# Twelve weight subtractions of the convolution stage: from VectorE to GpSimd

## Chip, cores and metric

The kernel runs on one core of one Trainium2 chip. The metric is the device time of one execution, in microseconds (us): the median of several runs, 2775.04 us before the change. Engines are named as in the profile: PE (TensorE), PEld (its weight loads), DVE (VectorE), ACT (ScalarE), POOL (GpSimd, Pool in the text), SP (SyncE, which here only issues transfers). Each engine works through its own instructions in order; semaphores join them.

## What is computed

One inference step of a two-layer decoder trunk, for a prompt of 512 tokens and 8 sequences of 4 new tokens, 544 columns in all, with a model width of 1024. Layer 0 has one combined input projection, whose columns are split into sliding-window attention (q, k, v) and a Mamba-2 mixer (z, xBC, dt):

```python
proj = h @ w_in
q, k, v = proj[..., :o1], proj[..., o1:o2], proj[..., o2:o3]
z, xbc, dt_raw = proj[..., o3:o4], proj[..., o4:o5], proj[..., o5:]
xpad = jnp.concatenate([conv_state.astype(xbc.dtype), xbc], axis=1)
conv = conv_b
for j in range(CONV_W):                       # CONV_W = 4
    conv = conv + xpad[:, j:j + t_len] * conv_w[j]
xbc_c = jax.nn.silu(conv)
```

xBC has 3072 channels. After it come the chunked scan over xBC and dt, an output projection, an MLP, layer 1 (dilated attention and an MLP) and a final norm. All data are fp32.

## The kernel before

**Split matmuls.** PE multiplies in the fp32r format. To keep the accuracy of fp32, each operand is split into a high part (rounded to fp32r) and a low part (what the rounding left), and three products are added: high x high, low x high, high x low.

**Groups.** Weights come in groups of 1024 x 256 columns, held in SBUF as 128 x 2048. `groups()` numbers them: 0 and 1 are kv_dt, 2 to 13 are xbc (the twelve convolution groups), 14 to 17 are q, then z and the rest. For each group G, SP loads `w_raw` (L639, after the low split of group G-2), ACT writes `w_hi` (L936, after the load and after PE has finished group G-2), and DVE subtracts, `w_lo = w_raw - w_hi` (L1378). All three have two buffers. PE (`group`, L2117) waits for `w_lo`, then multiplies two chunks of 128 columns, 48 matmuls of 272 columns each, into two PSUM buffers `gp`; a chunk waits until the chunk before the last is drained.

**The convolution stage.** In turn G, DVE (L1450 to L1483) first runs `split`, which makes the low part of group G+1, and then for each of the two chunks: drains `gp` into `cin` while scaling by `rstd` (L1459, L1461, L1463), makes the first tap into `cacc` (L1471) and adds three taps (L1474, `cacc = cin * w + cacc`), and then takes one small step of the softplus of dt (L1423 to L1448; at chunk 6 it holds a reciprocal of 544 columns). L1471 waits for a small copy of ACT into `cin` (L978). ACT (L965 to L999) first makes the high part of group G+1, then for each chunk copies the convolution state (L978) and the tails (L984, L987) and applies SiLU (L993, L995).

**Pool.** Its program (L2635) waits for DVE's drain of the k chunk, issues two DMAs, waits for `rows_out` (DVE's copies of `v_row0` and `kv_new0`, L1414 and L1415, which follow the low split of group 2 on DVE and the transposes L2146 to L2148 of PE), issues 19 more DMAs (L2641 to L2647), and then enters the loop of the scan (L2649), whose first wait is for data that are there only after the convolution stage. During the convolution stage Pool has no work.

The steps of the prediction touch L1378, L1414, L1459 to L1474, L936, L978, L2134 and L2641 to L2649.

Of the kernel before, what the change touches and what calls it, by code (L numbers as in the profile page):

```python
# [15 lines left out]
F32 = mybir.dt.float32  # L16
F32R = mybir.dt.float32r
ACT = mybir.ActivationFunctionType
ALU = mybir.AluOpType
# [67 lines left out]
def groups():  # L87

    order = [("kv_dt", 2), ("xbc", 12), ("q", 4), ("z", 8)]
    order += [("out0_0", 4), ("out0_1", 4), ("out0_2", 4), ("mlp0", 32)]  # L90
    order += [("odd", 40), ("mlp1", 32)]
    first, at = {}, 0
    for name, n in order:
        first[name] = at
        at += n
    return first, dict(order), at


G0, NG, G_END = groups()
# [64 lines left out]
def n_inter(T):  # L164

    return sum(0 < c < 4 for g, c in SSD[:T])
# [72 lines left out]
def build(nc, a, o, scratch):  # L239

    ctx = ExitStack()
    with ctx:
        def sem(name):
            return ctx.enter_context(nc.semaphore(name))

        def at(name, offset, shape, dt=F32):
            return nc.alloc_sbuf_tensor_at(name=name, shape=shape, dtype=dt, offset=offset)
# [11 lines left out]
        w_raw = at("w_raw", pos, [P, 2, KC, GW]); pos += 2 * KC * GW * 4  # L259
        w_hi = at("w_hi", pos, [P, 2, KC, GW], F32R); pos += 2 * KC * GW * 4  # L260
        w_lo = at("w_lo", pos, [P, 2, KC, GW], F32R); pos += 2 * KC * GW * 4
# [12 lines left out]
        xbc = at("xbc", pos, [P, XC, R]); pos += XC * ROW  # L274
# [14 lines left out]
        q = A0  # L289
# [5 lines left out]
        q = B0  # L295
# [12 lines left out]
        q = S0 + ROW  # L308
# [6 lines left out]
        q = S0 + 4 * ROW  # L315
# [10 lines left out]
        q = A0  # L326
# [7 lines left out]
        q = A0  # L334
        f_bc = over_a("f_bc", [P, 2, 3, R])
        q = B0
# [16 lines left out]
        q = A0 + 6 * ROW  # L353
# [5 lines left out]
        q = B0  # L359
# [9 lines left out]
        q = U0  # L369
# [16 lines left out]
        q = S0  # L386
# [4 lines left out]
        q = S0 + ROW  # L391
# [3 lines left out]
        q = S0 + 2 * ROW  # L395
# [5 lines left out]
        q = pos  # L401
# [18 lines left out]
        w_hi_done = sem("w_hi_done")  # L420
        w_lo_done = sem("w_lo_done")
# [939 lines left out]
        def _(dve):  # L1361
# [7 lines left out]
            def split(ph, it, s):  # L1369

                G, s1 = G0[ph] + s, (s + 1) % 2
                dve.wait_ge(w_hi_done, it * 2 + (G + 2))
                if isinstance(it, int) and G0["q"] <= it * 2 + G + 1 < G0["z"]:
                    nc.vector.scalar_tensor_tensor(out=w_lo[:, s1], in0=w_raw[:, s1], scalar=HEAD_DIM ** -0.5,
                                                   in1=w_hi[:, s1].bitcast(F32), op0=ALU.mult,
                                                   op1=ALU.subtract).then_inc(w_lo_done, 1)
                    return
                nc.vector.tensor_tensor(w_lo[:, s1], w_raw[:, s1], w_hi[:, s1].bitcast(F32),  # L1378
                                        ALU.subtract).then_inc(w_lo_done, 1)
# [25 lines left out]

            E_ = G0["kv_dt"]
            split("kv_dt", 0, 0)
            for c in range(2):
                dve.wait_ge(mm_done, 2 * E_ + c + 1)
                nc.vector.tensor_tensor(stage[:, c].rearrange("p (h n) -> p h n", h=2), gp[:, c, :, 0:HALF],  # L1410
                                        rstd[:].rearrange("p (h n) -> p h n", h=2), ALU.mult).then_inc(drained, 1)
            split("kv_dt", 0, 1)
            dve.wait_ge(v_turned, 1)
            nc.vector.tensor_copy(v_row0[:], mp[:, 2, :].rearrange("p (t f) -> p t f", t=4)).then_inc(rows_out, 1)  # L1414
# [35 lines left out]
            def body(it, last):  # L1450
                for s in range(2):
                    split("xbc", it, s)
                    for c in range(2):
                        n = 2 * s + c
# [323 lines left out]
            for g in range(4):  # L1778
                G = G0["out0_0"] + g
# [855 lines left out]
        def _(pool):  # L2635
# [10 lines left out]

            pool.dma_start(scratch["vn0"], kv_new0[:, 1]).then_inc(out_done, 16)  # L2647

            for T, (g, c) in enumerate(SSD):  # L2649
                w = P if c < 4 else NS  # L2650
                pool.wait_ge(heads_in[T % 3], 16 * (T // 3 + 1))
                if c == 4:
                    if g == 0:
                        nc.gpsimd.memset(c_msk[:], 0.0).then_inc(c_msk_zero, 1)
                        pool.wait_ge(c_msk_zero, 1)
                    else:
                        pool.wait_ge(c_h_mm, g)
                    nc.gpsimd.tensor_copy(c_msk[:].rearrange("p (b k) -> p b k", b=NB)[:, :, 0:NT],
                                          xbc[:, 20 + g, SEQ:R].rearrange("p (b t) -> p b t", t=NT)).then_inc(c_msk_done, 1)
                elif c:  # L2660
                    pool.wait_ge(ea_done, n_inter(T + 1))
                neg = (c_at["neg"] if c < 4 else c_at["neg_s"]).rearrange("p (o k) -> p o k", o=1)
                nc.gpsimd.tensor_tensor(decay[0:w, T % 3, :, 0:w], decay[0:w, T % 3, :, 0:w], neg.to_broadcast([w, 8, w]),
                                        ALU.add).then_inc(masked, 1)
                if 0 < c < 4:
                    nc.gpsimd.tensor_tensor(c_exp[:, T % 2, :, 0:w], c_exp[:, T % 2, :, 0:w],
                                            xbc[:, 20 + g:21 + g, c * P:c * P + w].to_broadcast([P, 8, w]),
                                            ALU.mult).then_inc(c_exp_done, 1)
# [195 lines left out]
```

## Time and profile before

| | |
|---|---|
| median of 3 runs | 2775.04 us (2771.96 to 2777.78) |
| profiled execution, its own time | 2782.28 us |
| span of its records | 2780.6 us |
| busy: PE, DVE, ACT, POOL | 2455.1, 1368.6, 725.5, 389.9 us |
| mean granted TensorE clock | 0.916 |

The span runs from the first to the last instruction of one execution that the hardware profiler took. A row of the timeline gives the start in us, the duration in us, the engine and line, the operation with output and inputs, and in brackets the idle time ahead of it and what ended it. A group of rows that a view merges carries a count (x3). The granted clock is the share of full speed that PE was given.

### The profile page before, as it was taken

To read this page: it belongs to the slowest core of one execution; us is meant where nothing else is said; L and a number is where in the kernel's file an instruction comes from. 1 tells how busy PE (TensorE), PEld (TensorE's weight loads), DVE (VectorE), ACT (ScalarE), POOL (GpSimd) and SP (SyncE) were. 2 spreads that over 40 slices of the span, in tenths; PEclk is the share of its full clock that TensorE was granted. 3 is DMA by queue.
4 is the path that set the end of the run, shared out by engine and by line. 5 is a ranking of instruction groups with operands and counts; after the bars stand their busy time and mean duration, and the time that the engine had idled before them with its cause. 6 is when DMAs were issued, how large, how long until landed. Compare 5 with 4: busy or idle time off the path is not lost.

```text
span 2780.6 us, 43294 instructions
## 1 busy us (share of the span) xinstructions
PE 2455.1 (88%) x17994; PEld 2306.3 (83%) x17994; DVE 1368.6 (49%) x1874; ACT 725.5 (26%) x1466; POOL 389.9 (14%) x224
## 2 busy tenths in 40 slices
PE   5998998856559999999998998998899897899997
PEld 4986666645348999999997998998898797899997
DVE  4785776523247453344555354445535512533444
ACT  3332232212225222222312322322222221311221
POOL 1000332200000000000044134034214401000000
PEclk9998999967769999999999998999999956999999
DMA  4226766551232268777568477377556613578775
GB/s 143 64 86 217 257 235 234 188 209 56 35 127 93 85 227 272 256 256 262 205 218 265 156 229 234 107 231 224 185 162 232 219 62 106 197 257 271 265 262 183
DMA packets 295607, 526.07 MB, mean 189 GB/s; under 512 B 29184, under 2 KB 265072, under 8 KB 291488
## 3 DMA queue, kind: packets, MB, share of 16 engines
q1 hardware_dynamic: 284176, 331.71, 37.9%
q10 hardware_dynamic: 5888, 177.91, 17.5%
q0 software_dynamic: 5408, 14.56, 1.4%
q8 instruction: 95, 1.56, 0.2%
q14 instruction: 40, 0.33, 0.0%
HBM read 490.40 MB, written 210.91 MB: 252 GB/s over the span
## 4 chain that ended last, share of the span: by engine, by line
PE 68%; DVE 10%; DMA 10%; issue 4%; ACT 3%; POOL 3%; SPq 1%; DVEq 0%; ACTq 0%; POOLq 0%
PE gp L2134 34%; PE gp L2615 10%; DMA uk<-in_dil_k 6%; PE gp L2275 5%; PE mp L2573 4%; POOL uq L2719 3%; DVE cacc L1474 2%; PE mp L2505 2%; PE gp L2332 1%; DMA at_v<-tmp_v 1%; PE mp L2475 1%; DVE sc_t L1997 1%; PE mp L2230 1%; DMA tmp_stats_s<-sm_ms 1%; DVE hs_t L1598 1%
## 5 line engine op out<-in xcount | busy, mean ns | idle before, releaser
L2134 PE MATMUL gp<-a_hi,w_hi 128*128 128x272 f32 x1584 | 332.0, 291 | 12.0 <-DVE cin L1463 10.9
L2134 PE MATMUL gp<-a_lo,w_hi 128*128 128x272 f32 x1584 | 330.4, 290 | 0.0
L2134 PE MATMUL gp<-a_hi,w_lo 128*128 128x272 f32 x1584 | 329.0, 289 | 0.0
L2134 PE MATMUL gp<-b_hi,w_hi 128*128 128x272 f32 x1280 | 268.8, 291 | 31.7 <-DVE b_lo L1760 31.7
L2719 POOL TENSOR_TENSOR uq<-uq,uk 128x1024 f32<-128x1024 f32 x96 | 240.9, 2513 | 335.2 <-DMA uk<-in_dil_k 335.0
L2615 PE MATMUL gp<-a_hi,w_hi 128*128 128x272 f32 x1152 | 273.0, 319 | 0.1
L2134 PE MATMUL gp<-b_lo,w_hi 128*128 128x272 f32 x1280 | 267.1, 290 | 0.0
L2134 PE MATMUL gp<-b_hi,w_lo 128*128 128x272 f32 x1280 | 266.0, 290 | 0.0
L2134 PEld LDWEIGHTS gp<-a_hi,w_hi 128*128 128x128 f32 x1584 | 252.1, 190 | 14.9 <-DVE cin L1463 12.7
L2134 PEld LDWEIGHTS gp<-a_hi,w_lo 128*128 128x128 f32 x1584 | 251.5, 190 | 0.0
L2134 PEld LDWEIGHTS gp<-a_lo,w_hi 128*128 128x128 f32 x1584 | 249.8, 191 | 0.0
L2615 PE MATMUL gp<-a_hi,w_lo 128*128 128x272 f32 x1152 | 245.2, 295 | 0.0
L2615 PE MATMUL gp<-a_lo,w_hi 128*128 128x272 f32 x1152 | 244.5, 295 | 0.0
L2134 PEld LDWEIGHTS gp<-b_hi,w_hi 128*128 128x128 f32 x1280 | 203.4, 190 | 34.3 <-issue 27.2
L1997 DVE TENSOR_REDUCE sc_t<-uq 128x16 f32<-128x1024 f32 x96 | 116.6, 1218 | 191.5 <-POOL uq L2719 191.5
L2134 PEld LDWEIGHTS gp<-b_hi,w_lo 128*128 128x128 f32 x1280 | 203.3, 191 | 0.0
L2134 PEld LDWEIGHTS gp<-b_lo,w_hi 128*128 128x128 f32 x1280 | 202.0, 191 | 0.0
L2615 PEld LDWEIGHTS gp<-a_hi,w_hi 128*128 128x128 f32 x1152 | 185.2, 198 | 4.5 <-issue 2.6
L2615 PEld LDWEIGHTS gp<-a_hi,w_lo 128*128 128x128 f32 x1152 | 188.0, 196 | 0.0
L2615 PEld LDWEIGHTS gp<-a_lo,w_hi 128*128 128x128 f32 x1152 | 187.5, 196 | 0.0
L1225 ACT ACTIVATE w_hi<-w_raw 128x2048 fp32r<-128x2048 f32 x63 | 120.2, 1908 | 230.3 <-PE gp L2134 230.3
L1860 DVE TENSOR_TENSOR w_lo<-w_raw,w_hi 128x2048 fp32r<-128x2048 f32 x62 | 142.1, 2292 | 66.7 <-ACT w_hi L1225 66.3
(348 smaller groups left out, 3981.4 us busy)
## 6 DMA issues: line engine op xcount, KB each, us to landing
out_dil_ks<-in_dil_k ACTq DMA_DIRECT2D x32, 2044.0 KB
out_dil_vs<-in_dil_v ACTq DMA_DIRECT2D x32, 2044.0 KB
uq<-tmp_rows SPq DMA_DIRECT2D x96, 512.0 KB, 4.8
w_raw<-in_odd_w_in SPq DMA_DIRECT2D x36, 1024.0 KB, 8.2
w_raw<-in_w_up SPq DMA_DIRECT2D x32, 1024.0 KB, 7.7
w_raw<-in_w_down SPq DMA_DIRECT2D x32, 1024.0 KB, 8.0
uk<-in_dil_k SPq DMA_DIRECT2D x64, 512.0 KB, 6.2
vr<-in_dil_v SPq DMA_DIRECT2D x64, 512.0 KB, 5.0
```

What stands on the lines that cost most here:

```text
L1225: nc.scalar.activation(w_hi[:, s1], w_raw[:, s1], ACT.Copy, scale=scale).then_inc(w_hi_done, 1)
L1474: ins = nc.vector.scalar_tensor_tensor(out=cacc[:, c, 0:COUT], in0=cin[:, c, j:j + COUT], scalar=wb[:, 0, j:j + 1], in1=cacc[:, c, 0:COUT] ...
L1598: st.link(nc.vector.tensor_tensor(hs_t[:, b], hs_t[:, b], cols(eas[:, b, 8 * g:8 * g + 8], P), ALU.mult))
L1860: nc.vector.tensor_tensor(w_lo[:, s1], w_raw[:, s1], w_hi[:, s1].bitcast(F32), ALU.subtract).then_inc(w_lo_done, 1)
L1997: nc.vector.tensor_reduce(sc_t[:, g].rearrange("p (h n) -> p h n", n=NS)[:, :, b * NT:(b + 1) * NT].rearrange("p h t -> p t h"), uq[:, n % ...
L2134: m = nc.tensor.matmul(gp[:, c, h, 0:HALF], w[:, sl, k, c * P:(c + 1) * P], x[:, k, h * HALF:(h + 1) * HALF], start=n < 2, stop=n >= 46)
L2230: m = nc.tensor.matmul(mp[0:NS, 3, :], c_msk[:, NS * b:NS * b + NS], hs_t[:, b].rearrange("p h e -> p (h e)"), start=(b == 0), stop=(b == ...
L2275: m = nc.tensor.matmul(gp[:, c, h, 0:HALF], w[:, G % 2, part, c * P:(c + 1) * P], x[:, part, h * HALF:(h + 1) * HALF], start=part == 0 and ...
L2505: m = nc.tensor.matmul(out, pt1[:, j], v[:, at, f], start=(n == 0), stop=(n == len(rows) - 1))
L2573: m = nc.tensor.matmul(out[:, :, t:t + 1], vr[L % 3][:, t, f], pt[:, g, hs, b * NT + t:b * NT + t + 1], start=False, stop=(g == 2), skip_g ...
L2615: m = nc.tensor.matmul(gp[:, gc, h, 0:HALF], w[:, k, n * P:(n + 1) * P], x[:, k, h * HALF:(h + 1) * HALF], start=k == 0 and j == 0, stop=k ...
L2719: nc.gpsimd.tensor_tensor(uq[:, n % 2], uq[:, n % 2], k, ALU.mult).then_inc(item_mul, 1)
```

## The change

DVE's `split` returns at once for groups 2 to 13; it waits neither for the high part nor for anything else there. Pool makes the twelve low parts in a loop, after its DMA issues and ahead of the scan's loop. Before DVE makes the low part of group 14, it waits until `w_lo_done` has reached 14, so that the count keeps its order.

```diff
             def split(ph, it, s):
 
                 G, s1 = G0[ph] + s, (s + 1) % 2
+                if isinstance(it, int) and G0["xbc"] <= it * 2 + G + 1 < G0["q"]:
+                    return
                 dve.wait_ge(w_hi_done, it * 2 + (G + 2))
+                if isinstance(it, int) and it * 2 + G + 1 == G0["q"]:
+                    dve.wait_ge(w_lo_done, G0["q"])
                 if isinstance(it, int) and G0["q"] <= it * 2 + G + 1 < G0["z"]:
...
             pool.dma_start(scratch["vn0"], kv_new0[:, 1]).then_inc(out_done, 16)
 
+            for G in range(G0["xbc"], G0["q"]):
+                pool.wait_ge(w_hi_done, G + 1)
+                nc.gpsimd.tensor_tensor(w_lo[:, G % 2], w_raw[:, G % 2], w_hi[:, G % 2].bitcast(F32),
+                                        ALU.subtract).then_inc(w_lo_done, 1)
+
             for T, (g, c) in enumerate(SSD):
```

## Rows read from the trace of the kernel before

**Rows 1.** The page, part 1: busy time, share of the span, instructions

```profile
PE 2455.1 (88%) x17994; PEld 2306.3 (83%) x17994; DVE 1368.6 (49%) x1874; ACT 725.5 (26%) x1466; POOL 389.9 (14%) x224
```

**Rows 2.** The chain that ended last, 140 to 226 us, shares by line

```profile
by line: DVE cacc L1474 31.8%; issue 21.6%; PE gp L2134 11.4%; ACT w_hi L936 10.5%; DVE cacc L1471 8.2%; DVE cin L1459 4.6%; DVE cin L1461 3.9%; DVE dt_w L1440 2.5%; ACT xbc L995 2.0%; DVE cin L1463 1.3%; ACT xbc L993 1.0%; ACT tails L984 0
```

**Rows 3.** Waits, 71 to 230 us: us in total, times, longest us

```profile
DVE w_lo L1378 <- ACT w_hi L936: 22.4, 10, 2.6
...
PE gp L2134 <- DVE cin L1463: 10.9, 8, 2.6
```

**Rows 4.** Timeline of DVE: reciprocal, one turn of the stage, the last taps

```profile
109.85 3.54 DVE L1433 RECIPROCAL dt_w<-dt_w 32x544 f32<-32x544 f32 x1
...
161.14 2.29 DVE L1378 TENSOR_TENSOR w_lo<-w_raw,w_hi 128x2048 fp32r<-128x2048 f32 x1 [2.08 <-ACT w_hi L936]
163.35 0.43 DVE L1459 TENSOR_TENSOR cin<-gp,rstd 128x272 f32<-128x272 f32 x1
...
164.23 0.58 DVE L1471 TENSOR_SCALAR cacc<-cin,conv_wb 128x568 f32<-128x568 f32 x1
...
168.00 0.44 DVE L1459 TENSOR_TENSOR cin<-gp,rstd 128x272 f32<-128x272 f32 x1
...
171.93 0.71 DVE L1440 SCALAR_TENSOR_TENSOR dt_w<-dt_w 32x544 f32<-32x544 f32 x1
174.70 2.29 DVE L1378 TENSOR_TENSOR w_lo<-w_raw,w_hi 128x2048 fp32r<-128x2048 f32 x1 [2.07 <-ACT w_hi L936]
...
222.91 2.50 DVE L1474 SCALAR_TENSOR_TENSOR cacc<-cin,conv_wb,cacc 128x568 f32<-128x568 f32 x3
```

**Rows 5.** Timeline of ACT in the same turn

```profile
172.71 1.90 ACT L936 ACTIVATE w_hi<-w_raw 128x2048 fp32r<-128x2048 f32 x1
174.51 0.21 ACT L978 ACTIVATE cin<-cst 128x24 f32<-128x24 f32 x1
```

**Rows 6.** Timeline of PE, DVE and Pool at the stage's start

```profile
52.38 0.27 PE L2148 MATMUL mp<-ident,stage 128*32 128x128 f32 x1
...
55.21 0.68 DVE L1414 COPY v_row<-mp 128x512 f32<-128x512 f32 x1
...
56.51 0.77 POOL L2641 DMA_DIRECT2D tmp_v<-v_row  x1 [3.16 <-DVE kv_new L1415]
...
58.52 0.41 PE L2134 MATMUL gp<-a_hi,w_hi 128*128 128x272 f32 x2
...
64.73 0.44 DVE L1459 TENSOR_TENSOR cin<-gp,rstd 128x272 f32<-128x272 f32 x1 [1.71 <-PE gp L2134]
...
65.77 0.53 POOL L2647 DMA_DIRECT2D tmp_vn<-kv_new  x1
...
70.74 0.44 DVE L1459 TENSOR_TENSOR cin<-gp,rstd 128x272 f32<-128x272 f32 x1 [2.01 <-PE gp L2134]
```

**Rows 7.** Pool's subtractions and products by line: ns min/median/max, first and last start, forms

```profile
L2719 POOL TENSOR_TENSOR uq<-uq,uk x96: 2338/2380/4466, 1402.6 to 2206.4; 128x1024 f32<-128x1024 f32 x96
...
L2663 POOL TENSOR_TENSOR decay<-decay,consts x20: 716/2518/3437, 254.0 to 542.6; 128x1024 f32<-128x1024 f32 x16, 32x256 f32<-32x256 f32 x4
```

**Rows 8.** DVE and Pool at the same time (timeline); L1554 by line, ns min/median/max

```profile
1402.55 4.66 DVE L1904 SCALAR_TENSOR_TENSOR w_lo<-w_raw,w_hi 128x2048 fp32r<-128x2048 f32 x1 [1.28 <-ACT w_hi L1251]
1402.65 6.82 POOL L2719 TENSOR_TENSOR uq<-uq,uk 128x1024 f32<-128x1024 f32 x2
...
L1554 DVE TENSOR_SCALAR b_msk<-b_row,bmask x32: 271/277/2402, 259.8 to 487.0; 96x128 fp32r<-96x128 f32 x32
```

**Rows 9.** PE after idle time (timeline); last, a window: length, busy by engine, clock

```profile
36.04 0.82 PE L2134 MATMUL gp<-a_hi,w_hi 128*128 128x272 f32 x2 [1.10 <-DVE w_lo L1398]
...
41.65 0.54 PE L2134 MATMUL gp<-a_hi,w_hi 128*128 128x272 f32 x2
...
123.16 0.52 PE L2134 MATMUL gp<-a_hi,w_hi 128*128 128x272 f32 x2 [2.56 <-DVE cin L1463]
...
123.16:129.36 6.20, 6.20 (x37) 6.20 (x38) 5.95 (x11) 1.50 (x7) 0.00 (x0) 0.72 0.54 169
```

## The prediction

> **What bounds the kernel now.** TensorE (PE) is busy 88% of the span [rows 1], but that is an average; the change lies in the convolution stage alone, from about 58 to 225 us, so I read that stage. The chain of waits inside it [rows 2] belongs mainly to DVE (the four-tap sums at L1474), then to ACT's high split (L936); PE holds 11%. The waits of the stage [rows 3] say the same: DVE waited for ACT's high split before ten of its low splits, 22.4 us in all, and PE waited eight times for DVE to drain a PSUM buffer, 10.9 us. So DVE and ACT turn in a ring and PE follows.
>
> One turn of that ring is to be read on DVE [rows 4]: low split at 161.14, drain of chunk 0 (163.35), its taps from 164.23, a softplus step, drain of chunk 1 (168.00), its taps, a softplus step (171.93), the wait for ACT, and the next low split at 174.70. A turn is 13.56 us. ACT's part [rows 5]: the taps end near 172.0, then SiLU, then the high split from 172.71 to 174.61. PE needs less for a group: it gives DVE a chunk at 64.73 and the next at 70.74 [rows 6], 6.01 us each, 12.02 for two. What comes after the stage (the dt columns, the scan) starts from DVE's last taps, so a shift of those shifts the end.
>
> **The change part by part.** All of it is summed against the profiled execution (2782.3 us, span 2780.6), which is 7.2 us above the median of 2775.0; I add the difference to the median.
>
> *Removed from DVE:* twelve low splits of 2.29 us, and their waits for ACT. *Added to Pool:* the same twelve, after Pool's 19 DMA issues that follow DVE's v_row and kv_new copies, and ahead of its scan loop. *Added wait:* DVE's split of group 14 waits for Pool's last one; Pool is done with that about half a turn earlier, so it costs nothing. SP's weight loads wait for the low split as before; a later split makes them later, but a load has more than a group's time before its high split, so also nothing. The scan's Pool work starts only when the stage is over: nothing.
>
> *Price of one split on Pool.* No Pool row has 128x2048. The nearest rows [rows 7]: 128x1024 takes 2380 ns (median), the shortest form, 32x256, 716. That is (2380-716)/768 = 2.17 ns an element, so 2380 + 1024 x 2.17 = 4.6 us. Ends: 4.5 (with the minimum of 2338) and 4.76 (twice 2380). I take 4.6, the line through measured sizes. The Trainium skill, "GPSIMD Engine Reference", section "Elementwise — side-by-side cycle accounting", gives 4497 ns for an fp32 add of this very width; by it the sum below would be about 1.1 us smaller. No row here shows it.
>
> *Term 1, the first group.* Now DVE makes group 2's low split just before its v_row copy at 55.21, and PE starts group 2 without a pause at 58.52 [rows 6]. In the new kernel Pool first issues its DMAs. These come earlier, because DVE copies v_row as soon as PE's transposes end (52.38 + 0.27 = 52.65, with 0.1 of latency 52.75), 2.46 us before 55.21. Pool's first of them moves from 56.51 to 54.05 and the last ends at 65.77 + 0.53 - 2.46 = 63.84. The high split of group 2 is long done. So Pool subtracts from 63.9 to 68.5, and PE starts at 68.55: 10.0 us late. Nothing covers this; PE has no other work there. Ends: 9.9 and 10.2.
>
> *Term 2, the clock after that pause.* At the kernel's start PE ran the same matmuls at half pace from 36.04 to 41.65, 12 pairs in 5.61 us [rows 9], where full pace is 6.01/24 = 0.25 a pair, so 2.6 us were lost. After an idle time of 2.56 us the granted clock of the next chunk was 0.72 in the mean, part of it at the lower of the two levels, 1.2 GHz. Ends: 0 and 2.6. I take 2, since this idle time (10 us) is nearer to the start's. Groups 2 and 3 run at PE's pace, so it counts.
>
> *Term 3, ten turns.* Groups 2 and 3 are split while DVE is idle. For groups 4 to 13 Pool starts right after ACT's high split, when DVE has drained the next chunk 0 and wants its taps. Those taps read two SBUF tensors. Where a DVE instruction with two SBUF inputs met a Pool one [rows 8], the DVE one took 4.66 us instead of 2.29, which is 2.28 plus Pool's 2.38, and two Pool ones took 6.82 instead of 4.76: one waits for the whole other. The one-input TENSOR_SCALAR does it too: 277 ns in the median, 2402 beside Pool. So DVE's taps of chunk 0 wait until Pool ends. In the turn [rows 4] the low split (161.14 to 163.35, 2.21) goes, and the drain of chunk 0 (163.35 to 164.23, 0.88) hides under ACT and Pool; 4.6 + 0.05 comes in. Net 4.65 - 2.21 - 0.88 = +1.56 a turn, ten times 15.6. The eleventh ring, into group 14, keeps DVE's split and changes by nothing. If the first tap (0.58 of L1471) slips ahead of Pool, as ACT's small copy behind the high split ends at 174.72 against 174.61 [rows 5], Pool starts as much later and fewer taps remain: no difference. Ends: 10 x 0.86 = 8.6 (Pool 4.5, and L1471 not blocked, 0.6 less) and 10 x 1.72 = 17.2.
>
> PE waits some 3 us before each of those groups, but DVE comes for its chunk 0 only some 8 us after Pool's end (taps 3.0, softplus 0.7, drain 0.9, taps 3.0, softplus 0.7 [rows 4]), and PE delivers after 6.4 (6.01 and 0.3 to 0.4 of latency, estimated).
>
> **Sum:** 10.0 + 2 + 15.6 = +27.6 us; 2775.0 + 27.6 = **2802.6 us**. The ends add to +18.5 and +30.0, that is 2793.5 to 2805.
>
> **The rivals.**
>
> *A, the two engines pass each other (not slower).* If the taps did not wait for Pool, DVE would have some 8 us of work in a group and PE would set the pace, with Pool's split just fitting: from a chunk's end 0.3 + 4.0 (drain, taps) + 2.6 (ACT) + 4.65 = 11.6, under 12.02. The last chunk would end at 68.55 + 2 + 12 x 12.02 = 214.8 and its taps at 219.1. The reciprocal [rows 4], 3.54 and the 0.4 of the step before it, exceeds DVE's slack of 6.0 - 4.0 a chunk by 1.9 and the 0.4 of slack above takes some of it: 1.5 more, 220.6 instead of 225.4 (the last taps of before). That is -4.8 us, 2770.2. It decides if a tap beside Pool's split stays near 0.81 us. For it: Pool's and DVE's waits are not named as such in any view. Against it: all three rows [rows 8]. Chance 0.11; without the clock's 2 us it would be clearly faster.
>
> *B, the clock falls in every turn.* The 3 us of idle time ahead of each group could drop PE to 1.2 GHz for all of chunk 0: at 0.47 instead of 0.25 a pair, 24 pairs take 5.3 us more, of which DVE's lateness covers 8.0 - 6.4 = 1.6. Ten times 3.7 is +37 on top: 2839.6. For it: 2.56 us of idle time brought the clock down once [rows 9]. Against: only for part of a chunk, the mean being 0.72. Chance 0.08; a milder form lies in the range.
>
> *C, Pool is slower where it writes fp32r.* No Pool row has such an output. If it cost as much again, 4.4 us for each of eleven splits, +48: 2851. Chance 0.05.
>
> That the change does nothing is excluded by the source: the first low split stands behind Pool's DMAs.
>
> **How the numbers follow.** Forecast 0.74; A 0.11, B 0.08, C 0.05; 0.02 for anything else. The range reaches past the forecast's own ends (2793.5 to 2805) to mild forms of B above and a partial overlap with Pool below, and leaves out the rest: 2786 to 2816. A measurement of this kernel tells about 0.2% from no change, 5.5 us. Slower by more: forecast, B, C and a part of the rest, 0.88. Within: most of A, 0.08. Faster: the part of A without the clock's loss, 0.04.
>
> **What would show it.** Right: Pool's first subtraction ends near 68.5 and PE's gap before group 2 is near 10 us; Pool's splits last 4.6 us alone; in each later group one of L1471 or the first L1474 takes several us instead of 0.58 or 0.81; the turn at softplus steps is about 15.1 us instead of 13.56; DVE's last taps of the stage end near 253; the later stages keep their lengths. Wrong: L1471 and L1474 keep their times while Pool works (A); 0.50 in PE's clock through each chunk 0 and DVE waiting for PE at L1459 (B); splits of 9 us (C); or a scan stage that gives back part of the shift.

## The result, and the profile after

| | before | after |
|---|---|---|
| median of 4 runs each, taken together | 2776.41 us | 2811.71 us |
| lowest and highest | 2771.96, 2788.15 | 2805.16, 2817.85 |
| profiled execution, its span | 2782.28, 2780.6 us | 2807.23, 2805.6 us |
| mean granted TensorE clock | 0.916 | 0.911 |

The ratio is 1.0114, with a 95% interval of 1.008 to 1.0147: slower by 22 to 41 us, 31.7 us in the middle (2776.41 x 0.0114); the two medians, of four runs each, lie 35.3 us apart. The two profiled executions differ by 25.0 us, inside that interval. The prediction was +27.6 us, 2802.6.

New lines push the numbers of the code down by a few: DVE's low splits are L1378 and L1382 now, its drains L1463 to L1467, the first tap L1475, the other taps L1478, the softplus step quoted here L1444, PE's matmuls L2138, Pool's new subtraction L2655.

Part 1 of the page of after: busy time, share, instructions.

```profile
PE 2462.3 (88%) x17994; PEld 2313.9 (82%) x17994; DVE 1385.3 (49%) x1862; ACT 724.7 (26%) x1466; POOL 439.7 (16%) x236
```

Against [rows 1], DVE has twelve instructions fewer and yet 16.7 us *more* busy time. Twelve splits of 2.29 us, 27.5 us, have left it, so some 44 us of busy time came in. Most of it is in one line, by line from 57 to 264 us of after (busy us, mean ns, idle time before it):

```profile
L1475 DVE TENSOR_SCALAR cacc<-cin,conv_wb 128x568 f32<-128x568 f32 x24 | 53.2, 2216 | 17.9 <-ACT tails L984 17.5
```

The same 24 taps took 24 x 0.58 = 13.9 us at the duration of [rows 4], so 39 of the 44 us are here. An engine that is busy in this view can be one that stands still inside an instruction.

How far the stage moves the rest is measured between two instructions of DVE: from its copy of dt_raw (58.72 us before, 57.88 after) to its copy dt_t behind the stage (230.76 and 254.94). The length is 172.04 us before and 197.06 after, +25.02. The span grew by 25.0. So all of it lies here, and nothing behind the stage gave any of it back (ahead of the stage this execution is 0.84 us earlier, behind it 0.82 longer). Two windows of equal length behind it, of after and then of before, say so too (columns: stretch, length, busy time and count of PE, PEld, DVE, ACT, POOL, granted clock, DMA share, GB/s):

```profile
255.00:724.00 469.00, 379.52 (x2405) 291.96 (x2405) 249.37 (x381) 114.20 (x322) 84.73 (x41) 0.84 0.57 197
```

```profile
231.00:700.00 469.00, 379.84 (x2406) 291.88 (x2406) 249.21 (x381) 114.66 (x323) 85.17 (x41) 0.84 0.57 197
```

**The start of the stage.** Timeline of after (start, duration, engine and line, operation, idle time ahead and what ended it), and two windows in the columns above:

```profile
53.16 0.77 POOL L2645 DMA_DIRECT2D tmp_v<-v_row  x1 [0.65 <-DVE kv_new L1419]
...
62.46 0.53 POOL L2651 DMA_DIRECT2D tmp_vn<-kv_new  x1
63.09 9.02 POOL L2655 TENSOR_TENSOR w_lo<-w_raw,w_hi 128x2048 fp32r<-128x2048 f32 x2
...
67.84 0.79 PE L2138 MATMUL gp<-a_hi,w_hi 128*128 128x272 f32 x2 [10.00 <-POOL w_lo L2655]
...
76.73 0.44 DVE L1463 TENSOR_TENSOR cin<-gp,rstd 128x272 f32<-128x272 f32 x1 [18.13 <-PE gp L2138]
...
82.73 0.44 DVE L1463 TENSOR_TENSOR cin<-gp,rstd 128x272 f32<-128x272 f32 x1 [2.00 <-PE gp L2138]
...
67.84:73.42 5.58, 5.58 (x25) 5.58 (x25) 0.00 (x0) 0.00 (x0) 4.27 (x1) 0.50 0.62 190
73.42:82.70 9.28, 9.28 (x75) 9.28 (x75) 3.86 (x7) 2.47 (x6) 0.00 (x0) 0.99 0.35 114
```

The high split was done, the DMA issues were not: Pool's first subtraction starts behind the 19th of them, and PE stands for 10.00 us. Then PE works at 0.50, the lower level of 1.2 GHz, for 5.58 us, and at 0.99 again. DVE gets chunk 0 8.89 us after PE's start (76.73 - 67.84), where it was 6.21 before (64.73 - 58.52, [rows 6]): 2.68 us lost.

**One turn**, timeline of DVE and Pool of after (POOL rows stand at the end of this fence):

```profile
178.51 0.44 DVE L1463 TENSOR_TENSOR cin<-gp,rstd 128x272 f32<-128x272 f32 x1
...
180.66 4.70 DVE L1475 TENSOR_SCALAR cacc<-cin,conv_wb 128x568 f32<-128x568 f32 x1 [1.30 <-ACT tails L984]
185.40 2.50 DVE L1478 SCALAR_TENSOR_TENSOR cacc<-cin,conv_wb,cacc 128x568 f32<-128x568 f32 x3
...
189.45 0.58 DVE L1475 TENSOR_SCALAR cacc<-cin,conv_wb 128x568 f32<-128x568 f32 x1
...
195.38 4.75 DVE L1475 TENSOR_SCALAR cacc<-cin,conv_wb 128x568 f32<-128x568 f32 x1 [1.30 <-ACT tails L984]
...
180.52 4.53 POOL L2655 TENSOR_TENSOR w_lo<-w_raw,w_hi 128x2048 fp32r<-128x2048 f32 x1 [10.18 <-ACT w_hi L936]
195.24 4.58 POOL L2655 TENSOR_TENSOR w_lo<-w_raw,w_hi 128x2048 fp32r<-128x2048 f32 x1 [10.19 <-ACT w_hi L936]
```

The turn is 14.72 us (180.52 to 195.24) against 13.56 [rows 4]. The tap of chunk 0 begins 0.14 us behind Pool's subtraction and ends 0.31 us behind its end (185.36 against 185.05); the same tap of chunk 1, with Pool idle, takes 0.58. DVE is as long occupied as Pool, and ACT, which needs both chunks' taps, comes later by that.

By line, Pool's twelve (ns min/median/max, first and last start), and the waits of after from 60 to 235 us (us in total, times, longest):

```profile
L2655 POOL TENSOR_TENSOR w_lo<-w_raw,w_hi x12: 4503/4559/4609, 63.1 to 225.1; 128x2048 fp32r<-128x2048 f32 x12
```

```profile
POOL w_lo L2655 <- ACT w_hi L936: 112.0, 10, 17.3
...
PE gp L2138 <- POOL w_lo L2655: 30.0, 10, 10.0
...
DVE cin L1463 <- PE gp L2138: 21.4, 4, 18.1
```

DVE's wait for ACT's high split [rows 3] is gone; Pool has it now. PE waits ten times for Pool, the first time 10.0 us, then nine times 2.2 us in the mean. Yet DVE waits only four times for PE, 18.1 of the 21.4 us at the start, and 2.00 of the other 3.3 us for group 2's second chunk (82.73 above), as before the change ([rows 6], 70.74). So the nine short waits cost next to nothing.

### The profile page after: what moved, and what is told of

Read it like the earlier page. It is cut to its first block, busy times and chain, and to the rows that moved or that the text cites. A ratio compares the mean times of both kernels' runs of the same rounds, so it can differ in the third digit from the quotient of the medians.

```text
span 2805.6 us, 43291 instructions
## 1 busy us (share of the span) xinstructions
PE 2462.3 (88%) x17994; PEld 2313.9 (82%) x17994; DVE 1385.3 (49%) x1862; ACT 724.7 (26%) x1466; POOL 439.7 (16%) x236
## 3 DMA queue, kind: packets, MB, share of 16 engines
q8 instruction: 95, 1.56, 0.2%
## 4 chain that ended last, share of the span: by engine, by line
PE 68%; DVE 12%; DMA 10%; issue 3%; ACT 3%; POOL 3%; SPq 1%; DVEq 0%; ACTq 0%; POOLq 0%
PE gp L2138 33%; PE gp L2619 10%; DMA uk<-in_dil_k 6%; PE gp L2279 5%; PE mp L2577 4%; POOL uq L2728 2%; DVE cacc L1475 2%; DVE cacc L1478 2%; PE mp L2509 2%; DVE sc_t L2001 1%; PE gp L2336 1%; DMA at_v<-tmp_v 1%; PE mp L2479 1%; PE mp L2234 1%; DMA tmp_stats_s<-sm_ms 1%
## 5 line engine op out<-in xcount | busy, mean ns | idle before, releaser
L2138 PE MATMUL gp<-a_hi,w_hi 128*128 128x272 f32 x1584 | 334.5, 293 | 32.3 <-POOL w_lo L2655 30.0
L2138 PE MATMUL gp<-a_lo,w_hi 128*128 128x272 f32 x1584 | 331.8, 291 | 0.0
L2138 PE MATMUL gp<-a_hi,w_lo 128*128 128x272 f32 x1584 | 331.1, 291 | 0.0
L2138 PE MATMUL gp<-b_hi,w_hi 128*128 128x272 f32 x1280 | 268.6, 291 | 33.5 <-DVE b_lo L1764 33.5
L2138 PEld LDWEIGHTS gp<-a_hi,w_hi 128*128 128x128 f32 x1584 | 253.8, 192 | 35.6 <-issue 31.9
L2138 PE MATMUL gp<-b_lo,w_hi 128*128 128x272 f32 x1280 | 267.1, 290 | 0.0
L2138 PE MATMUL gp<-b_hi,w_lo 128*128 128x272 f32 x1280 | 266.1, 290 | 0.0
L2138 PEld LDWEIGHTS gp<-a_hi,w_lo 128*128 128x128 f32 x1584 | 253.6, 192 | 0.0
L2138 PEld LDWEIGHTS gp<-a_lo,w_hi 128*128 128x128 f32 x1584 | 251.7, 192 | 0.0
L2138 PEld LDWEIGHTS gp<-b_hi,w_hi 128*128 128x128 f32 x1280 | 203.4, 190 | 36.1 <-issue 28.6
L2138 PEld LDWEIGHTS gp<-b_hi,w_lo 128*128 128x128 f32 x1280 | 203.3, 190 | 0.0
L2138 PEld LDWEIGHTS gp<-b_lo,w_hi 128*128 128x128 f32 x1280 | 202.0, 191 | 0.0
```

The source lines that it names most:

```text
L2138: m = nc.tensor.matmul(gp[:, c, h, 0:HALF], w[:, sl, k, c * P:(c + 1) * P], x[:, k, h * HALF:(h + 1) * HALF], start=n < 2, stop=n >= 46)
```

## The experiments

The theory: the cost has two parts that add, a start that Pool's queue delays (with the clock behind it) and ten turns in which DVE's first tap waits for all of Pool's subtraction. The rival for the turns: it is the length of the longer ring (ACT, then a 4.6 us split in place of 2.29, then PE) and not a collision; then PE's wait for `w_lo` would be what counts, and moving the taps' operands would change nothing. Each run is read twice: by its ratio to the kernel before on the same chip, and by the stage's length between the two instructions named above (before: 172.04 us; the difference to it in brackets). "To the scan" is the length from the same start to the scan's first low split on DVE, 192.86 us before.

### One part alone: DVE keeps groups 2 and 3

Pool makes groups 4 to 13. Its added wait for `w_lo_done` keeps that count in order.

```diff
+                if isinstance(it, int) and G0["xbc"] + 2 <= it * 2 + G + 1 < G0["q"]:
+                    return
...
+            for G in range(G0["xbc"] + 2, G0["q"]):
+                pool.wait_ge(w_hi_done, G + 1)
+                pool.wait_ge(w_lo_done, G)
...
```

> DVE makes the low split of groups 2 and 3 again, Pool those of groups 4 to 13. Theory (the loss is a start pause of 10.0 us, 2.65 us of half pace after it, and ten turns that are 1.2 us longer because DVE's first tap waits for Pool's whole split): the pause and the half pace go, the ten turns stay. Last taps of the stage near 237.6 in a trace that starts as that of before (225.4 + 12.2), first tap of chunk 0 still 4.7 us beside Pool, total +12 us against before (ratio 1.0044). Rival 1 (all of the loss is the start): ratio 1.000. Rival 2 (the turns grow because Pool is just slower, the start is absorbed): same time as the changed kernel, +25 to +31 us.

Measured: ratio 1.0041 (1.0022 to 1.006); stage 184.25 us (+12.21), to the scan +12.43. Timeline:

```profile
168.18 4.73 DVE L1475 TENSOR_SCALAR cacc<-cin,conv_wb 128x568 f32<-128x568 f32 x1 [1.30 <-ACT tails L984]
...
168.04 4.56 POOL L2656 TENSOR_TENSOR w_lo<-w_raw,w_hi 128x2048 fp32r<-128x2048 f32 x1 [10.19 <-ACT w_hi L936]
182.78 4.59 POOL L2656 TENSOR_TENSOR w_lo<-w_raw,w_hi 128x2048 fp32r<-128x2048 f32 x1 [10.18 <-ACT w_hi L936]
```

A turn of 14.74 us and the blocked tap, without any pause at the start. The ten turns cost 12.2 us, 1.2 each.

### The other part alone: Pool makes only groups 2 and 3

```diff
+                if isinstance(it, int) and G0["xbc"] <= it * 2 + G + 1 < G0["xbc"] + 2:
+                    return
+                if isinstance(it, int) and it * 2 + G + 1 == G0["xbc"] + 2:
+                    dve.wait_ge(w_lo_done, G0["xbc"] + 2)
...
+            for G in range(G0["xbc"], G0["xbc"] + 2):
...
```

> Pool makes the low split of groups 2 and 3 only, DVE all others. Theory: PE's pause of 10 us before group 2 and 2.6 us of half pace stay, every later turn is as before (13.57 us at softplus steps): +12.6 us (ratio 1.0045). Rival (PE has 1.5 us of slack a turn, so the ring catches up): 0 to +3 us at the stage's end.

Measured: ratio 1.0057 (1.0034 to 1.008); stage 184.39 us (+12.35), to the scan +12.85. Its waits, 60 to 235 us, name the pause again:

```profile
PE gp L2138 <- POOL w_lo L2655: 10.0, 1, 10.0
```

The two parts add: 12.21 + 12.35 = 24.56 us, against 25.02 for both.

### The start mended: Pool subtracts ahead of its DMA issues

All twelve stay on Pool; the first two come ahead of the wait for `rows_out` and the 19 issues.

```diff
+            pool.wait_ge(w_lo_done, 2)
+            for G in range(G0["xbc"], G0["xbc"] + 2):
+                pool.wait_ge(w_hi_done, G + 1)
...
             pool.wait_ge(rows_out, 2)
...
+            for G in range(G0["xbc"] + 2, G0["q"]):
...
```

> The changed kernel, but Pool makes the low split of groups 2 and 3 ahead of its 19 DMA issues instead of behind them. Theory (the start pause is the queue of DMA issues, not Pool's speed): Pool ends group 2 near 57.6, PE has no pause above 0.5 us before group 2 and no half pace, the rest as with DVE making these two: ratio 1.004 to 1.005 against before, 0.993 against the changed kernel. Rival (Pool's 4.6 us for the first group stop PE wherever they stand): a pause of 4 us or more and half pace after it, +17 to +20 us.

Measured: ratio 1.0053 (1.0035 to 1.0072); stage 184.20 us (+12.16), to the scan +12.79. Timeline at the start, and a window behind PE's first matmuls:

```profile
53.26 4.62 POOL L2647 TENSOR_TENSOR w_lo<-w_raw,w_hi 128x2048 fp32r<-128x2048 f32 x1
...
58.32 0.41 PE L2138 MATMUL gp<-a_hi,w_hi 128*128 128x272 f32 x2
...
58.00:64.60 6.60, 6.60 (x55) 6.60 (x55) 0.79 (x2) 2.03 (x2) 4.02 (x1) 1.00 0.51 161
```

PE starts at 58.32 without a pause and at full clock. So it was the place in Pool's queue that cost 12.9 us (25.02 - 12.16), the lower clock included, and not that Pool is slower than DVE: its 4.62 us fit ahead of PE's start here.

### Half of Pool's subtraction

As in the first experiment, but Pool subtracts four of the eight 128-row blocks of a group; the low part of the other four is left as it was.

```diff
+                nc.gpsimd.tensor_tensor(w_lo[:, G % 2, 0:4], w_raw[:, G % 2, 0:4], w_hi[:, G % 2, 0:4].bitcast(F32),
+                                        ALU.subtract).then_inc(w_lo_done, 1)
```

> As the kernel with groups 4 to 13 on Pool, but Pool subtracts only the first half of each (128x1024); the low part of the other four blocks of 128 rows is left as it was. Theory (the first tap waits for Pool's end): Pool 2.4 us, first tap 2.5 instead of 4.7 us, turn at softplus steps 14.7 - 2.2 = 12.5 us, stage end about 9 us earlier than before (225.4 -> 216). Rival (the turn does not hang on Pool's length): turns of 14.7 us.

Measured: stage 162.59 us (-9.45). The one total, 2780.2 us, lies within the spread of the kernel before beside it (2771.3 to 2795.0) and says nothing. Timeline:

```profile
167.37 2.55 DVE L1475 TENSOR_SCALAR cacc<-cin,conv_wb 128x568 f32<-128x568 f32 x1 [1.30 <-ACT tails L984]
...
167.22 2.38 POOL L2656 TENSOR_TENSOR w_lo<-w_raw,w_hi 128x1024 fp32r<-128x1024 f32 x1 [10.18 <-ACT w_hi L936]
```

The tap again ends 0.32 us behind Pool (169.92 against 169.60). Pool's time fell by 2.18 us (4.56 to 2.38), the turn by 2.17 (14.74 to 12.57, 154.65 to 167.22). Between these two sizes Pool's duration enters the turn one for one.

### Taps summed in PSUM

As in the first experiment, and `cacc` is put into a PSUM buffer that is free during the stage, so that L1478 reads one SBUF tensor and one PSUM tensor and L1475 writes PSUM. PE's transposes of dt, which use that buffer next, wait for ACT's last SiLU (`xbc_ready`).

```diff
-        cacc = at("cacc", B0 + 2 * (CIN + 1) * 4, [P, 2, CIN + 1])
+        cacc = mp[:].rearrange("p (c h) n -> p c (h n)", c=2)
...
+                pe.wait_ge(xbc_ready, XC)
```

> As the kernel with groups 4 to 13 on Pool, but DVE's tap sums are kept in PSUM, so that each tap reads one SBUF tensor, and PE's dt transposes wait for the last SiLU. Theory (taps and Pool's split exclude each other because both read SBUF through one side): the taps keep about 0.8 us beside Pool, PE sets the pace with 12.0 us a group, the stage ends 14 to 17 us earlier than before (ratio 0.994 to 0.995). Rival (Pool's length in the ring of ACT, Pool and PE is what costs): turns of 14.7 us as without PSUM, +12 us. If the first tap in PSUM loses its fast form it should take 0.75 instead of 0.58.

Measured: ratio 0.997 (0.995 to 0.999); stage 161.14 us (-10.90), to the scan -14.80. Timeline of one turn, and the chain that ended last, 140 to 200 us (one line, shares by line):

```profile
154.59 0.88 DVE L1475 TENSOR_SCALAR mp<-cin,conv_wb 128x568 f32<-128x568 f32 x1 [0.23 <-ACT tails L984]
155.50 2.52 DVE L1478 SCALAR_TENSOR_TENSOR mp<-cin,conv_wb,mp 128x568 f32<-128x568 f32 x3
157.93 1.70 DVE L1444 SCALAR_TENSOR_TENSOR dt_w<-dt_w 32x544 f32<-32x544 f32 x1
...
154.46 4.60 POOL L2657 TENSOR_TENSOR w_lo<-w_raw,w_hi 128x2048 fp32r<-128x2048 f32 x1 [7.53 <-ACT w_hi L936]
```

```profile
by line: PE gp L2138 93.1%; DVE mp L1478 4.1%; DVE mp L1475 1.5%; issue 0.7%; DVE cin L1465 0.7%; DVE cin L1467 0.2%; DVE cin L1463 0.1%
```

All four taps pass while Pool's 4.60 us last; the softplus step behind them, which reads two SBUF tensors, is stopped until Pool ends (1.70 us instead of 0.71). Pool's split is as long as ever, and the turn falls from 14.74 to 12.12 us, PE's own pace. So the longer ring was not the cause, and the collision was. The total gained less than expected (0.3%, not 0.5 to 0.6%): 14.8 us were won up to the scan's first split, 8.3 us (0.3% of 2779.99) came out in the ratio, with an interval of 2.8 to 13.9. Where the rest went isn't settled. Of the 14.8 us, 3.9 lie behind the stage and go with another edit of this run, PE's added wait (next experiment).

### The same without Pool: is it the PSUM alone?

The kernel before with the PSUM edit above, PE's added wait included, and nothing on Pool.

> The kernel before (all low splits on DVE) with the tap sums in PSUM and nothing else. Theory (the gain of the kernel with both comes from Pool's split running beside taps that do not wait for it; PSUM by itself only makes the first tap 0.87 instead of 0.58 us): two first taps a turn, 0.6 us longer turns (14.2 at softplus steps), stage end about 7 us later than before, ratio 1.002 to 1.003. Rival (the PSUM taps are what gained, Pool or not): ratio 0.995 to 0.998.

Measured: ratio 1.0003 (0.9989 to 1.0017); stage 178.02 us (+5.98), to the scan +2.36. The turn is 14.10 us:

```profile
163.66 2.29 DVE L1378 TENSOR_TENSOR w_lo<-w_raw,w_hi 128x2048 fp32r<-128x2048 f32 x1 [2.02 <-ACT w_hi L936]
...
177.76 2.29 DVE L1378 TENSOR_TENSOR w_lo<-w_raw,w_hi 128x2048 fp32r<-128x2048 f32 x1 [2.01 <-ACT w_hi L936]
```

A first tap into PSUM costs 0.87 us instead of 0.58, twice a turn: 0.58 us, against 0.54 that the turn grew. The stage came out as expected, the total didn't: 3.6 us are back at the scan's first split. 2.4 of them stand in DVE's wait for PE's dt sums behind the stage (7.58 us before, 5.22 here), the rest in its wait for the next group's first chunk (1.48 and 0.22). The traces show why these waits shrink. Two windows of the dt sums, of before and of this run, in the columns used above:

```profile
232.64:240.48 7.84, 7.84 (x33) 5.33 (x33) 0.34 (x3) 0.00 (x0) 0.00 (x0) 0.50 0.00 0
```

```profile
238.87:243.28 4.41, 4.41 (x35) 3.08 (x33) 0.00 (x0) 0.00 (x0) 0.00 (x0) 1.00 0.00 0
```

Before, PE multiplies the next group during the stage's last taps, stands for 8.73 us and makes the sums at 0.50. Here it stands first, for the last SiLU, and then multiplies until the sums begin, which it makes at 1.00. So these 3.6 us go with the added wait of PE and not with the taps; that is read from the traces, no run has the wait alone. What counts here: PSUM taps alone win nothing. They win only together with the move to Pool.

### Pool only writes

As in the first experiment, but Pool sets `w_lo` to zero in place of the subtraction. The product high x low of groups 4 to 13 is left out by that.

```diff
+                nc.gpsimd.memset(w_lo[:, G % 2].bitcast(F32), 0.0).then_inc(w_lo_done, 1)
```

> As the kernel with groups 4 to 13 on Pool, but Pool sets these low parts to zero (a memset) and reads nothing; the low product of those groups is left out so. Theory (what a three-address tap waits for is Pool's reading): the taps with two SBUF inputs keep 0.81 us while Pool works. For the first tap, a one-input instruction in its fast form, there are two cases: it waits for Pool's end as before if that form takes the write side too, or keeps 0.58. Turns at softplus steps of 12.0 to 12.6 us. Rival (any Pool instruction on SBUF stops these DVE instructions): the taps stretch by what is left of the memset.

Measured: stage 157.79 us (-14.25). Timeline:

```profile
164.25 1.95 DVE L1475 TENSOR_SCALAR cacc<-cin,conv_wb 128x568 f32<-128x568 f32 x1 [1.30 <-ACT tails L984]
...
164.08 1.81 POOL L2656 MEMSET w_lo<- 128x2048 f32 x1 [10.15 <-ACT w_hi L936]
```

The one-input first tap waits for a Pool instruction that reads nothing, too (end 166.20 against 165.89). The other taps came after the memset's end, so this run doesn't say whether a write stops them. The turn, 11.96 us with 1.81 us of Pool (164.08 less 152.12, the memset before), is a third point near the same line: 0.61 us less than with 2.38.

### Pool writes twice

Two memsets in a row, the second behind the first by a semaphore; the same product is left out.

```diff
+                nc.gpsimd.memset(w_lo[:, G % 2].bitcast(F32), 0.0).then_inc(zeroed, 1)
+                pool.wait_ge(zeroed, G - G0["xbc"] - 1)
+                nc.gpsimd.memset(w_lo[:, G % 2].bitcast(F32), 0.0).then_inc(w_lo_done, 1)
```

> As the kernel in which Pool only sets the low parts of groups 4 to 13 to zero, but twice, one after the other, with a wait between (1.81 us each); those low products are left out again. The first memset meets DVE's first tap, the second the three-address taps with two SBUF inputs. If these taps wait only for Pool's reading: first tap near 1.95 us, the three taps 2.50 us together beside the second memset. If they wait for any Pool access: 1.8 us more among them, and turns at softplus steps 1.8 us longer than 11.96.

Measured: stage 159.60 us (-12.44), turn 12.03 us. Timeline (DVE, then Pool):

```profile
166.53 1.86 DVE L1476 TENSOR_SCALAR cacc<-cin,conv_wb 128x568 f32<-128x568 f32 x1
168.42 2.50 DVE L1479 SCALAR_TENSOR_TENSOR cacc<-cin,conv_wb,cacc 128x568 f32<-128x568 f32 x3
...
166.27 1.81 POOL L2657 MEMSET w_lo<- 128x2048 f32 x1 [8.15 <-ACT w_hi L937]
168.14 2.00 POOL L2659 MEMSET w_lo<- 128x2048 f32 x1
```

The three taps with two SBUF inputs start while the second memset runs (168.14 to 170.14) and take their usual 2.50 us. So a write does not stop instructions with two SBUF inputs. Pool's subtraction, which reads and writes, does ([rows 8], and the softplus step of 1.70 us in the PSUM run), so its reads are needed for that. The first tap is stopped by a write alone; no run has a Pool instruction that only reads.

### Both mended: all twelve on Pool, ahead of its DMA issues, taps in PSUM

The edits of the third experiment and of the PSUM one together.

> The changed kernel mended in both places: Pool's low splits of groups 2 and 3 ahead of its DMA issues, and the tap sums in PSUM; all twelve splits on Pool. Theory: no pause ahead of group 2, taps beside Pool at about 0.81 us, PE's pace of 12.0 to 12.1 us a turn; stage end as in the kernel with groups 4 to 13 on Pool and taps in PSUM (14 to 15 us before that of the kernel before at the scan's first split), ratio 0.994 to 0.998.

Measured: ratio 0.9962 (0.9947 to 0.9977), 2772.06 against 2781.94 us; stage 161.15 us (-10.89), to the scan -14.70. The chain that ended last, 140 to 196 us, and two of Pool's splits, a turn of 12.14 us:

```profile
by line: PE gp L2138 100.1%
```

```profile
154.63 4.61 POOL L2661 TENSOR_TENSOR w_lo<-w_raw,w_hi 128x2048 fp32r<-128x2048 f32 x1 [7.53 <-ACT w_hi L936]
166.77 4.60 POOL L2661 TENSOR_TENSOR w_lo<-w_raw,w_hi 128x2048 fp32r<-128x2048 f32 x1 [7.53 <-ACT w_hi L936]
```

The same move of the same twelve subtractions is now faster than the kernel before, where it was 1.1% slower, because PE alone sets the pace of the stage (10.9 of the 14.7 us; the other 3.8 lie behind it, as in the run with PSUM taps alone).

## Why the prediction was right, step by step

**What bounds the stage.** A ring of DVE and ACT with PE following, and whatever lengthens the ring moves all that follows one for one. It held: +25.02 us in the stage, +25.0 in the span.

**Price of a split on Pool.** 4.6 us by extrapolation from half the size; measured 4.50 to 4.61, median 4.56. The Trainium skill, "GPSIMD Engine Reference", section "Elementwise — side-by-side cycle accounting", has 4497 ns for an add of that width; the trace agrees, and is some 1% above it.

**Term 1, the pause.** 10.0 us predicted, 10.00 measured as idle time (10.16 from start to start: PE began group 2 0.20 us ahead of DVE's copy of dt_raw before, and 9.96 behind it after). The steps were right too: the issues moved forward with `v_row`, and the subtraction began right behind the last of them, 63.9 predicted. Its 63.09 is the same once the 0.84 us are added by which this execution was earlier at the stage's start (58.72 - 57.88).

**Term 2, the clock.** 2 us taken, 2.68 measured, at the upper end (2.6). PE ran at 0.50 for 5.58 us, as long as it ran at half pace at the kernel's start (5.61, [rows 9]), so that row was the one to take whole, and I had shaded it towards the other. The row shows only 1.10 us of idle time ahead of it; the long idle time of the kernel's start stands ahead of four matmuls just before (timeline of before):

```profile
32.76 2.18 PE L2113 MATMUL mp<-ssq,ones 128*128 128x272 f32 x4 [32.76 <-DVE ssq L1396]
```

There the half pace is read from the matmuls alone: the clock column of the stretch from 36.04 to 41.65 says 1.00.

**Term 3, the ten turns.** 15.6 us predicted, 12.2 measured: the mechanism held and the size was off, 1.56 a turn against 1.22. What failed is "4.6 + 0.05 comes in", after which all taps were to follow in full. The first tap does not start anew when Pool ends: it ends 0.31 us behind Pool, not 0.58, so 0.27 of it is hidden. Pool's split is 4.53 to 4.58 here and not 4.65 with its start, which makes the other 0.1 us. The lower end named for this term (0.86) had set the whole 0.6 against it; the measured 1.22 lies between.

The reason behind the term held in every run with the taps in SBUF. The Trainium skill, "SBUF — State Buffer", section "Who interferes with whom", has it as a rule: a DVE instruction with two SBUF inputs contends with a GpSimd one that reads SBUF, not with one that only writes it. By the same section of the Trainium skill a DVE instruction in a two-port mode, which a TENSOR_SCALAR can enter, and a GpSimd one exclude each other, and the first to start holds the shared ports for its whole length. No view names the mode of an instruction; the times agree: 4.70 us instead of 0.58 beside a subtraction, 1.95 beside a memset, and 2.50, unchanged, for the three two-input taps beside a memset. By the rule the term is worked out as it was from [rows 8].

**The waits put at nothing.** They cost next to nothing: behind the pause DVE waits for PE three times, 3.3 us in all (21.4 - 18.1), of which 2.00 were there before, and PE's nine waits for Pool (2.2 us in the mean, some 3 predicted) lie inside the time in which DVE is busy.

**The rivals.** *A, the engines pass each other:* it fell; of the ten first taps that meet a subtraction nine take 4.67 to 4.76 us, and one that came later 2.67. The case describes the last experiment, where the taps no longer meet Pool: PE sets the pace at 12.14 us, near A's 12.02. *B, the clock falls in every turn:* it fell. After three of PE's nine waits (4.23, 2.44 and 2.85 us, until 140.64, 185.29 and 229.91) the granted clock of the next 6 us was 0.63, 0.72 and 0.72 in the mean, after the other six it was 1.00, and in all these turns DVE waited for PE once, 0.40 us. *C, fp32r output slows Pool:* it fell, 4.56 us.

**The sum.** 10.00 + 2.68 + 12.2 = 24.9 us, against 25.02 in the profiled pair. Two sizes were off in opposite ways, +0.7 and -3.4, so the profiled pair is 2.6 us under the forecast; that these partly cancel is luck. The ratio stands 4.1 us over the forecast (31.7 against 27.6), and its interval holds both.

## What to carry to other kernels

Before an elementwise step moves from DVE to Pool, look at what DVE does at that moment. Here DVE stood until Pool's subtraction ended where its instruction read two SBUF tensors or was a one-input TENSOR_SCALAR from SBUF to SBUF, and so Pool's duration entered the ring one for one; taps with their sums in PSUM passed. Before moving work, read what the receiving queue holds ahead of it: here 19 DMA issues of about half a microsecond stood for about half of the loss, and moving two instructions ahead of them took that half away. An accumulator in PSUM made the same move pay here: it cost DVE 0.3 us a chunk and took the collision away.

## What the runs showed of the hardware that was not expected

- A TENSOR_SCALAR of 568 columns is held until the end of a Pool instruction that only *writes* (1.95 and 1.86 us instead of 0.58 beside a memset of 1.81), while a three-operand tap from two SBUF tensors isn't (2.50 us for three, beside the second memset).
- The stopped TENSOR_SCALAR ends 0.31 us behind the other, not its full 0.58 (4.70 beside 4.53, 2.55 beside 2.38, 1.95 beside 1.81). The stopped softplus step with two SBUF inputs ends 0.57 us behind (159.63 against 159.06 in the PSUM run), where it takes 0.71 alone.
- Output into PSUM makes the first tap slower when nothing competes (0.87 against 0.58 us) and leaves the other taps as they were (2.52 against 2.50 for three), and with it neither is stopped by Pool's subtraction (0.88 and 2.52 beside 4.60).
- PE makes the same dt sums in 7.84 us at a granted clock of 0.50 after 8.73 us of idle time, and in 4.41 at 1.00 when it has multiplied just before.
